# A fused transformer and SSD block: another order of loads, highs, copies and norm sums around two down projections

### Which function is being tuned?

```python
def first_block(x, ...):
    ...
    x = x + gate_m * rmsnorm(mix, g_mix_post[l])
    h = rmsnorm(x, g_ffn_pre[l]) * (1.0 + scale_f) + shift_f
    f = (jax.nn.silu(h @ w_gate[l]) * (h @ w_up[l])) @ w_down[l]
    x = x + gate_f * rmsnorm(f, g_ffn_post[l])
    return x

def second_block(x, ...):
    h = x
    for i in range(DEPTH):
        h = h + hybrid_mixer(rmsnorm_2(h, norm_mix_w[i]), w_in[i], ...)
        h = h + swiglu(rmsnorm_2(h, norm_ffn_w[i]), w_gate[i], w_up[i], w_down[i])
    return rmsnorm_2(h, final_norm_w)

def swiglu(h, w_gate, w_up, w_down):
    return (jax.nn.silu(h @ w_gate) * (h @ w_up)) @ w_down
```

### What was edited?

On SyncE the reload of x in block two is issued before the loads of the next group's A21 and A22 and of O2, and not after them. In the last group S4 takes its place in the order of highs and lows before O2. On ScalarE the rounding of the last feed-forward rows comes before take_one in group 0, and take_one of group 1 one step later. At the end of block one the second mix_sum moves from the middle of first_units to before it; the high parts of the mixer's first weights are made in another order between the squares and splits; and VectorE's steps p4, c22 and c12 and their sums take other places.

```diff
--- before.py
+++ after.py
@@ -47,7 +47,7 @@
 ALONE = (0, 1, 2, 3, 20, 21)
 DN_A = ("A11", "S3", "A12", "S1", "S2", "S4", "O1", "A22", "O2")
 DN_FIRST = ("A21", "A11", "A22", "A12", "O1", "O2")
-DN_B = ("A11", "S3", "A12", "S2", "A22", "O2", "S4", "O1", "S1")
+DN_B = ("A11", "S3", "A12", "S2", "A22", "S4", "O2", "O1", "S1")
 DN_GROUPS = KT // 2
 DN_BLOCKS = ("A21", "A22", "A11", "A12", "O1", "O2")
 DN_BASE = tuple(len(DN_FIRST) * (g > 0) + len(DN_A) * max(g - 1, 0) for g in range(DN_GROUPS + 1))
@@ -811,6 +811,10 @@
                     if f == 0 and g == 0:
                         sp.wait_ge(unit_used, U_DN1)
                         sp.dma_start(wdtr[:, :, :], wdt[:, :, :]).then_inc(s_wdt, 16)
+                    if f == 1 and g == 0:
+                        sp.wait_ge(fl_ready, 2 * FT)
+                        sp.wait_ge(s_kept, 48)
+                        sp.dma_start(x[:, :, :], x_keep[:, :, :]).then_inc(s_restored, 16)
                     if not last:
                         dn_free(f, g, "A11")
                         load_dn(f, g + 1, "A21")
@@ -818,10 +822,6 @@
                         load_dn(f, g + 1, "A22")
                     dn_free(f, g, "A22")
                     load_dn(f, g, "O2")
-                    if f == 1 and g == 0:
-                        sp.wait_ge(fl_ready, 2 * FT)
-                        sp.wait_ge(s_kept, 48)
-                        sp.dma_start(x[:, :, :], x_keep[:, :, :]).then_inc(s_restored, 16)
                     if not last:
                         dn_free(f, g, "O1")
                         load_dn(f, g + 1, "A11")
@@ -1371,7 +1371,7 @@
                                    skip_group_check=True)
                 mm.then_inc(half_done if g == DN_GROUPS - 1 and name in LAST else unit_used, 1)
 
-            def dn_alone(f, g, name, halves, between=None):
+            def dn_alone(f, g, name, halves):
 
                 u = dn_at(f, g, name)
                 j = u % RING
@@ -1382,8 +1382,6 @@
                         w = whi[:, j, i * P:(i + 1) * P]
                         pe.matmul(z, w, fh(f, k, HALF[e]), start=fresh and i == 0, stop=False, skip_group_check=True)
                         pe.matmul(z, w, fl(f, k, HALF[e]), start=False, stop=False, skip_group_check=True)
-                if between is not None:
-                    between()
                 pe.wait_ge(*dn_low_at(f, g, name))
                 for e in halves:
                     z = dn_bank(g, {"O1": "ad", "O2": "cb"}[name][e])
@@ -1460,7 +1458,7 @@
                 pe.wait_ge(*dn_step_at(f, g, "two"))
                 dn_alone(f, g, "O2", (0, 1)).then_inc(unit_used, 1)
 
-            def dn_last(f, between, beside=lambda ks: None):
+            def dn_last(f, between):
 
                 g = DN_GROUPS - 1
                 dn_open(f, g)
@@ -1479,7 +1477,6 @@
                 pe.wait_ge(*dn_step_at(f, g, "p4"))
                 dn_product(f, g, "S4")
                 dn_alone(f, g, "O1", (1,)).then_inc(unit_used, RING + DN_SKIPPED)
-                beside(range(KT))
 
             def product(s, i):
 
@@ -1542,7 +1539,9 @@
             dn_first(0)
             for g in range(1, DN_GROUPS - 1):
                 dn_group(0, g)
-            dn_last(0, lambda: mix_sum(2, *dacc_at(0, 13), ssum_d), lambda ks: x_sum(2, ks))
+            dn_last(0, lambda: mix_sum(2, *dacc_at(0, 13), ssum_d))
+            x_sum(2)
+            mix_sum(3, *dacc_at(0, 15), ssum_d)
 
 
             def mixed(name, oh=None, ol=None, k0=0, each=None):
@@ -1569,8 +1568,6 @@
                             with_high(j, h3h, k, c)
                         pe.wait_ge(*h_low(2 + e, k))
                         mm = pe.matmul(AX[:, 1, c], wdt2[:, 64 * k:64 * k + P], h3l[:, k, c], start=False, stop=k == KT - 1)
-                        if e == 0 and k == 3:
-                            mix_sum(3, *dacc_at(0, 15), ssum_d)
                         if e == 1 and k == KT - 1:
                             mm.then_inc(dt_done, 1)
                         for j in range(3):
@@ -2150,8 +2147,8 @@
                 dn_high(f, 0, 3)
                 quad_gate(QUADS * f + QUADS - 1, 0)
                 take_three(f)
+                quad_ff_high(QUADS * f + QUADS - 1)
                 take_one(f, 0)
-                quad_ff_high(QUADS * f + QUADS - 1)
                 token_high(f, "t2")
                 dn_high(f, 0, 4)
                 dn_high(f, 0, 5)
@@ -2168,12 +2165,10 @@
                         dn_ahead(f, g, i)
                         if f == 0 and g == 1 and i == 6:
                             dt_high()
-                        if g == 1 and i == 0:
-                            take_one(f, g)
                         if i == 0:
                             dn_square(f, g - 1, "c21")
                             dn_square(f, g - 1, "c22")
-                        if g >= 2 and i == 1:
+                        if i == 1:
                             take_one(f, g)
                         if g == 1 and i == 3:
                             token_high(f, "t4")
@@ -2250,19 +2245,19 @@
 
             mix_rms(2)
             hi_after(0, half_at(0, "S1"))
-            x_squares(2, (0, 1))
-            hi_after(1, half_at(0, "O2b"))
-            x_squares(2, (2, 3, 4))
-            hi_after(2, half_at(0, "S4"))
-            x_squares(2, (5, 6, 7))
+            x_squares(2, (0, 1, 2))
+            hi_after(1, half_at(0, "S4"))
+            x_squares(2, (3, 4, 5, 6, 7))
             dn_square(0, DN_GROUPS - 1, "c22")
             dn_square(0, DN_GROUPS - 1, "c12")
             x_rms(2)
-            split_half(2, h3h, range(0, 5))
+            split_half(2, h3h, (0, 1))
             mix_rms(3)
-            split_half(2, h3h, (5,))
+            split_half(2, h3h, (2,))
+            hi(0, 4, U_SC + 2)
+            split_half(2, h3h, (3, 4))
             hi(0, 4, U_SC + 3)
-            split_half(2, h3h, (6, 7))
+            split_half(2, h3h, range(5, KT))
             x_squares(3, range(KT))
             x_rms(3)
             split_half(3, h3h, range(KT))
@@ -3175,8 +3170,8 @@
                     dn_take(f, g, "c11")
                 dn_take(f, g, "c21")
                 dn_acc(f, g, "c21") if f == 0 else dn_acc(f, g, "c11")
+                dn_take(f, g, "p4")
                 if f == 1:
-                    dn_take(f, g, "p4")
                     dn_take(f, g, "x22")
 
             dve.tensor_tensor(turn[:, 0:4], mod[:, 28:32], mod[:, 24:28], ALU.subtract).then_inc(t_step, 1)
@@ -3252,21 +3247,19 @@
 
             def late_piece(k):
 
-                if k == 0:
-                    dn_take(0, DN_GROUPS - 1, "p4")
                 if k == 3:
                     dn_take(0, DN_GROUPS - 1, "c22")
+                if k == KT - 1:
+                    dn_take(0, DN_GROUPS - 1, "c12")
 
             def late_sum(k):
 
-                if k == 1:
-                    dn_acc(0, DN_GROUPS - 1, "c12")
+                if k in (0, 1):
+                    dn_acc(0, DN_GROUPS - 1, "c22" if k == 0 else "c12")
 
             h_2 = (lambda k: cols("norm_mix_w_2", k, 1), None, h3h, h3l)
             dve.wait_ge(s_restored, 32)
             half_x(2, mixd, gffn, late_piece, old=x_old)
-            dn_acc(0, DN_GROUPS - 1, "c22")
-            dn_take(0, DN_GROUPS - 1, "c12")
             half_h(2, *h_2, late_sum)
             half_x(3, mixd, gffn, old=x_old)
             half_h(3, *h_2)
```

### What does the profiler show before the change?

The page is one execution under the profiler, slowest core; times in us unless marked ns, Lnnn a source line. Parts: engine busy times, 40 slices in busy tenths (PEclk is TensorE's granted clock), DMA queues, the critical chain, the costliest instruction groups (busy, mean ns, idle before and its releaser), DMA issues.

```text
span 1645.8 us, 25769 instructions
## 1 busy us (share of the span) xinstructions
PE 1617.1 (98%) x10240; PEld 1430.5 (87%) x10240; DVE 1178.1 (72%) x1552; ACT 777.2 (47%) x1058; POOL 646.0 (39%) x460
## 2 busy tenths in 40 slices
PE   7999999999999989999999999999999999999998
PEld 5787899999999988888888888887888789999997
DVE  6777758888877565577778788676113699887875
ACT  4756455455544345334534636445223445455433
POOL 3342343455510035444543434345444446554000
PEclk9999999999999999999999999999999999999999
DMA  8665223333333423322332333223323333333432
GB/s 294 217 216 180 97 84 116 115 104 112 112 94 107 157 103 101 119 103 79 113 111 95 104 102 103 91 89 91 102 90 143 116 100 103 104 113 116 135 106 71
DMA packets 93956, 193.68 MB, mean 118 GB/s; under 512 B 6000, under 2 KB 43120, under 8 KB 92688
## 3 DMA queue, kind: packets, MB, share of 16 engines
q1 hardware_dynamic: 93840, 192.06, 35.7%
HBM read 183.59 MB, written 8.45 MB: 117 GB/s over the span
## 4 chain that ended last, share of the span: by engine, by line
PE 88%; DVE 5%; issue 3%; ACT 1%; POOL 1%; DMA 1%; SPq 0%; DVEq 0%; POOLq 0%; ACTq 0%
PE PR L985 14%; PE PR L986 14%; PE PR L991 14%; PE PR L1514 4%; PE PR L1516 4%; PE PR L1521 4%; PE AX L1516 3%; PE AX L1514 3%; PE AX L1521 3%; PE PR L1365 2%; PE PR L1370 2%; PE PR L1364 2%; POOL wlo L892 1%; PE AX L1210 1%; PE AX L1648 1%
## 5 line engine op out<-in xcount | busy, mean ns | idle before, releaser
L892 POOL TENSOR_TENSOR wlo<-raw,whi 128x512 fp32r<-128x512 f32 (+1 forms) x328 | 441.0, 1371 | 664.1 <-ACT whi L1766 549.9
L985 PE MATMUL PR<-h3h,whi 128*128 128x512 f32 x608 | 245.5, 404 | 0.0
L986 PE MATMUL PR<-h3l,whi 128*128 128x512 f32 x608 | 240.4, 395 | 0.0
L911 POOL TENSOR_TENSOR wlo<-raw,whi 128x512 fp32r<-128x512 f32 x72 | 135.2, 1900 | 100.6 <-ACT whi L2024 100.6
L1766 ACT ACTIVATE whi<-raw 128x1024 fp32r<-128x1024 f32 x149 | 155.3, 1050 | 38.0 <-PE PR L991 31.3
L991 PE MATMUL PR<-h3h,wlo 128*128 128x512 f32 x608 | 154.2, 395 | 0.0
L1514 PE MATMUL PR<-ch,whi 128*128 128x256 f32 x560 | 136.3, 281 | 2.5 <-DVE gate L2917 1.2
L991 PEld LDWEIGHTS PR<-h3h,wlo 128*128 128x128 f32 x608 | 114.2, 188 | 27.6
L985 PEld LDWEIGHTS PR<-h3h,whi 128*128 128x128 f32 x608 | 114.4, 188 | 26.6 <-issue 1.2
L986 PEld LDWEIGHTS PR<-h3l,whi 128*128 128x128 f32 x608 | 114.4, 188 | 26.4 <-issue 1.0
L1516 PE MATMUL PR<-cl,whi 128*128 128x256 f32 x560 | 135.7, 281 | 0.0
(11 more groups left out here) (645 smaller groups left out, 4161.4 us busy)
## 6 DMA issues: line engine op xcount, KB each, us to landing
raw<-w SPq DMA_DIRECT2D x256, 512.0 KB, 3.6
cond<-wcond SPq DMA_DIRECT2D x48, 512.0 KB, 4.5
x_keep<-x SPq DMA_DIRECT2D x3, 2048.0 KB, 7.3
raw<-w SPq DMA_DIRECT2D x16, 256.0 KB, 2.6
abc_a<-acum_rows SPq DMA_DIRECT2D x8, 512.0 KB, 4.0
abc_b<-acum_rows SPq DMA_DIRECT2D x8, 512.0 KB, 4.2
x<-xin SPq DMA_DIRECT2D x2, 1024.0 KB, 8.1
raw<-w SPq DMA_DIRECT2D x16, 128.0 KB, 2.7
```

Of the source, the lines that this page charges most:

```text
L892: ins = pool.tensor_tensor(wlo[:, j, a:a + n], raw[:, j, a:a + n], whi[:, j, a:a + n], ALU.subtract)
L911: ins = pool.tensor_tensor(wlo[:, u % RING, a:a + 512], quad_w(s, PRODUCTS[i])[:, a:a + 512], whi[:, u % RING, a:a + 512], ALU.subtract)
L985: pe.matmul(bank, whi[:, j, w], part_of(oh, k0 + k), start=first and i == 0, stop=False)
L986: pe.matmul(bank, whi[:, j, w], part_of(ol, k0 + k), start=False, stop=False)
```

### What were the times without the change?

| what | value |
|---|---|
| median of 3 runs | 1648.78 us (1647.57 to 1651.2) |
| profiled execution | 1647.57 us, span 1645.8 us |
| TensorE busy | 1617.1 us, 98% |
| VectorE, ScalarE, GpSimd busy | 72%, 47%, 39% |
| TensorE on the chain that ended last | 88% |
| TensorE's waits between 560 and 610 us | 3.4 us for GpSimd's h3l, 2.0 us for ScalarE's h3h |

### What was predicted before the run?

TensorE, busy 98% of the span, was taken to bound the whole kernel. Gaps of 3.5 us (openings), 1 us (reload) and 2.7 us (join) summed to 7.2 us, so 1656 us, range 1651.5 to 1660.5.

### Did it help?

Slower: a run takes 0.72% more time than it did.

The changed kernel takes 1660.49 us (median of 5 executions, 1656.94 to 1662.91), the kernel before 1648.78 us (1644.24 to 1651.2). The ratio of the two is 1.0072, with a 95% interval of 1.0055 to 1.0088: 11.9 us slower (9.1 to 14.5). The profiled execution of the changed kernel took 1658.35 us, one of the shorter ones.

A forecast was written before the change was run, and what follows sets the result against it.

The forecast's parts named there:

- the reload of x: Block two: the 2 MB reload ahead of the A21, A22 and O2 loads delays VectorE and ScalarE's second copy; 1 us (0 to 3).
- Time can only come from gaps: Whole kernel: added time comes only from gaps on TensorE's queue, counted at three places, 7.2 us in sum.
- The copy of bank a behind the feed-forward roundings: Opening of each down projection: TensorE waits for ScalarE's copy before A12; 1.75 us per block, 3.5 us in both.
- The join, with the second norm sum ahead of the mixer's first units: Join to the mixer: first units start 2.2 us late, the old 3.4 us stall goes, first half ends 2.7 us later.
- The wait for the third low part: Join: GpSimd's low part of the third weight is ready at 596.2, so TensorE idles 4.7 us more.
- the clock was said to fall after the second gap: Join: after the 4.7 us idle TensorE runs at the lower clock, as it did before (0.54 granted in 600 to 606).
- The new place of the product S4: The new place of S4 in the order costs nothing.
- the 8 to 15 us forecast: Block two: the loads of A21, A22 and O2 come some 8 to 15 us later, VectorE's weight sums with them.
- The way named as the strongest to a time that is not slower: Join: clock stays full after the new gap, old stall and slow stretch (2.6 us) vanish, openings shrink; 1650 us. Same 0.08, faster 0.02.
- the openings shrink below 1 us: Down projections' openings, in the not-slower case: the stalls there shrink below 1 us each.

### Why the prediction had the places and most of the prices right, and the sum too small

The main cause of the slowdown: the change makes TensorE, which is busy 98% of the span, wait at three places where it did not wait before or waited less. Counted between fixed instructions of TensorE in one profiled execution of each kernel, this costs 1.8 us at the opening of each down projection, 2.6 us in group 1 of block two and 2.7 us at the join to the mixer, 9.0 us of the 11.9 us (9.1 to 14.5) measured. Putting parts back or changing them one at a time moved each of them. The remaining 3 us are in no wait of the profiled execution, and their cause stays open.

Two steps of the prediction failed. It put 1 us on the reload of x, which cost 2.6. And it took the sum of the gaps at three places for the whole change ("Time can only come from gaps"), where some 3 us of 11.9 lie outside them.

- The copy of bank a behind the feed-forward roundings was forecast at 1.75 us per block. It was a wait of 1.58 us and a delay of 1.8 us, and this move alone, made in the kernel before, cost 4.3 us (2.8 to 5.8) in both blocks together. Right in place and size.
- The join, with the second norm sum ahead of the mixer's first units, was forecast at 2.7 us, and the stretch between the sums of squares of the two token halves grew by 2.8 us, from 22.61 to 25.38. Some luck is in that: the same old join took 21.7 to 23.3 us in four traces. The wait for the third low part was forecast at 4.7 us and was 4.36. One step inside it was off without changing the sum: the clock was said to fall after the second gap, and it fell in the first, since the norm sum's matmuls took 1.22 us there in place of 0.59. With the third weight's high part alone made early, the kernel was 1.0036 of the one before in place of 1.0072 and the join shorter than before the change. So the loss is that ScalarE makes this high part only behind a norm that hangs on TensorE and VectorE.
- The new place of the product S4 in the last group was forecast to cost nothing, and no wait stands in the last groups of any of the traces.
- The term that failed by size is the reload of x: 1 us was put on it, with a bound of 3. The path was the one named: VectorE waited 7.56 us for the weight loads behind the 2 MB, its chain ran late, and ScalarE's second copy stood behind squares that needed that chain. TensorE waited 2.15 us for it, and the end moved by 2.6 us. With the reload put back alone the wait was gone and that stretch 2.6 us shorter. The loads were late by more than the 8 to 15 us forecast: the second landed at 1551.25 in place of 1529.04, 15.8 us later in the stage's own time, of which 8.3 us is SyncE holding it behind the reload's own wait and 7.6 us the longer landing. Block two's opening wait also hid a second one. With the first copy back ahead of the roundings and the reload still early, the low part of unit O1 came 1.9 us late and block two gained nothing; the reload and the second copy moved alone in the kernel before cost 5.3 us (3.0 to 7.6).
- With that term at 2.6 us the sum is 8.8 us, near 1657.6 us, close to the 9.0 us counted in the traces. What the forecast left out is what lies beyond the gaps, TensorE's clock first. The kernel before had a mean clock of 0.9955 over 23 executions (0.993 to 0.998), the changed one 0.989 to 0.994 in nine, and its executions at 0.989 took 1661.4 and 1662.9 us, those at 0.993 and 0.994 took 1656.9 to 1658.6. One trace, with the reload and the second copy moved alone, shows the clock fall behind one of the new waits: 2.18 us of waiting, then about 3 us at half the clock, 1.4 us lost. But the clock also fell where the change touches nothing: in two of the eight traces to 0.91 from 100 to 120 us, and in one behind a 2.0 us wait of the old join; and the start of the kernel, the same code in all eight, took 221.6 to 226.1 us. So the lower mean clocks fit the missing 3 us but do not show that the new gaps make them, as the long executions of the changed kernel left no trace. With the join and S4 as before and only the reload and both copies moved, the timed executions lay up to 7.7 us over the profiled one, at 0.990 to 0.992 against 0.996, and where they lost it stays open.
- The way named as the strongest to a time that is not slower, a clock that stays at full after the new gap, did not come about: half the clock was granted from 596 to 600 us and 0.66 from 600 to 606. Nor did the openings shrink below 1 us: they cost 1.8 us each at full clock.

The forecast of 1656 us with 1651.5 to 1660.5 was thus right in its direction and in three of its four terms, and its change of 7.2 us was too small against 11.9. The measured median of 1660.49 us stands at the very end of the range, and the ratio puts the changed kernel at 1660.7, just above it. The Trainium skill, "TensorE: Matmul & The Clock Gate", section "Part 1: The HAM clock gate", has the array's clock at two levels only, 1.2 and 2.4 GHz. The traces agree: the 128x256 matmuls start 0.21 us apart in the slow stretches and 0.12 us apart elsewhere, and a granted clock of 0.66 is a window with some of each.

### What carries over to other kernels?

On an engine that is busy 98% of the time, look at every instruction of another engine that frees a bank or a buffer for it, and ask what stands ahead of it in that engine's fixed order: a 0.4 us copy moved behind work that waits for a third engine cost 1.8 us each time. A load moved ahead delays what stood there twice, by its own wait on the issuing engine (8.3 us here) and by its transfer (7.6 us here). Its price shows only where the slack of the chain behind it ends, here at the second of two waits, since the first stood hidden behind another; such waits must not be added. Before a sum of waits is read as the whole difference, compare the profiled execution with the others: here its clock was 0.994 and that of most others 0.989 to 0.991.

### What did the runs show of the hardware?

TensorE's clock fell after one wait of 2.18 us (0.50 granted in the 2 us that followed), and stayed at full after waits of 1.57 to 1.58 us (two in each of five kernels' traces), of 1.87 and 1.91 us, and of 2.15, 2.31, 2.61 and 2.63 us at the same place as the 2.18 us. At the old join it fell behind the wait of 2.0 us in one trace (0.72 granted from 590 to 596 us) and stayed at full in three. So a gap of about 2 us can do either. It can also fall where the trace shows no idle time of TensorE: in two of the eight traces it went to half behind 16 matmuls of one column each, which took 1.84 us (0.68 granted from 112 to 116 us in the one with the reload put back), and in the other six it stayed at full there. The old join, with its waits of 2.0 and 3.4 us, took 21.7, 21.7, 22.6 and 23.3 us in four traces from the sum of squares of one token half to that of the other, without any change in its code.
